# Expert outputs scattered by token into two arrays, read back by plain loads

## The chip, the cores and the metric

The kernel runs on one core of one Trainium2 chip (trn2). The metric is the device time of one execution in microseconds; below, "time" means that.

## The reference, cut to what matters

One decoder layer: projections, a parallel mixer (linear attention and differential attention over a paged cache), an output projection, and then a mixture of experts. The change touches the last part, and one transfer early in the kernel. Each of the 1056 tokens (1024 of the prompt, 32 of the running sequences) picks one of 4 groups and in it two of 8 experts:

```
h = silu(xblk @ w1[ei]) * (xblk @ w3[ei]);  yb = h @ w2[ei]          # per block of 128 rows, ei its expert
contrib = yb[dest] * gate_s[:, None]                                   # gate of that token for that expert
out = zeros.at[tok_s].add(contrib)                                     # two rows for each token
y = h_residual + out
```

All outputs are float32. The three weight matrices of one expert are 2 MB each, and there are 32 experts; one expert gets 66 of the 2112 rows on average.

## The kernel before, in words

The program is a row of blocks. In a block each engine has its own instruction list, and the lists meet only through semaphores; a block ends with all engines at one barrier. `project` (L429 to 1009) makes the projections, `mixers` the attention, `merge_and_route` (L1782 to 2222) the output projection, the second norm and the routing, `experts` (L2227 to 2600) the 32 experts and up to 16 spare blocks for experts with over 128 rows, `combine` (L2604 to 2642) the gated sum and the result.

Every product is made from float32 values split into a high part (ScalarE cast to float32r) and a low part (VectorE difference), three matmuls for each: high by high, low by high, high by low.

**project.** GpSimd first fills 2 KB of each partition with zeros (L613) and, after the second unit of TensorE's work, writes them 8 MB wide over the spare part of the array `ys` in memory (L617). Later its list holds only gathers of the cache. TensorE's units are woven with the turning of the nine x tiles (L640), which wait for VectorE's normed tile `kT` (L890), and that for ScalarE's squares. ScalarE stores a unit's result into one of two staging buffers `st` (L810); before it uses a buffer again it waits until that buffer's store to memory has landed.

**Routing block** (second block of `merge_and_route`, L2155 to 2222). VectorE goes through a long chain of small operations, each waiting for the one before: it finishes the choice of experts, the place of each token in its expert's block, and the block of each choice (`block_of`). For each of the two choices j it builds `whose[j]`, one-hot of the block (L2176, 128x432). TensorE sums `hot` (one-hot of the place, times the token number, L1775) by `whose` over nine token tiles and two choices: 18 matmuls (L2219) whose result, `order[place, block]`, is the token in each place of each block (L2189). Places without a token hold 0. VectorE then computes the two gates of each token (L2191 to 2195) and, before that, `slots` (L2179, L2180), the row of `ys` where each token's result will be.

**Experts.** GpSimd gathers the 128 rows of `order[:, e]` from the normed tokens `xn` (L2390) after it has copied that column into `e_row` (L2387); places without a token fetch row 0. TensorE turns them (L2276), ScalarE and VectorE split them (`e_xh`, `e_xl`). A round e on TensorE: 48 matmuls of w1 and w3 for expert e, then the turning of the rows of e+1, then 24 matmuls of w2 for e-1, then the turning of the hidden rows of e (L2288). On ScalarE: casts of w2 of e-1 and of w1 and w3 of e+1, silu (L2324), the rows of e+1, `keep_y` (copy of the result of e-1 from PSUM to the one buffer `e_y`, L2330), the hidden rows. On VectorE: the low parts of the same weights (L2315, L2309), `times_up` (L2327), the low rows (L2318) and the low hidden rows (L2321). SyncE loads the weights, w1 and w3 in two halves each as soon as VectorE has finished with the half's buffer, and stores `e_y` as 512 KB into `ys` (L2361). So `keep_y` waits for the matmuls of e-1 and for the landing of the store before. The block starts with the gather for expert 0, and with the load of w2 of expert 0 (L2363); w1 and w3 of expert 0 were loaded and cast earlier.

**Combine.** For nine token tiles GpSimd gathers two times 128 rows of `ys` by `slots` into a ring of three pairs of buffers; VectorE adds gate times row twice (L2628, L2631) to the residual `cat`; SyncE stores the tile.

## Time and profile before

| | |
|---|---|
| median of 3 runs | 1903.62 us (1902.86 to 1907.18) |
| span of the profiled execution, first to last instruction | 1898.6 us |
| TensorE busy | 86% of the span, 100% in the middle of the experts |
| DMA, middle of the experts | 16 engines busy all the time, 406 GB/s |
| VectorE, ScalarE, GpSimd busy | 68%, 45%, 20% |

The profile gives no time of its own for that execution beside the span; the median of the runs is 5.0 us above the span, and that is taken as what lies around it. The span divides into `project` (to about 440 us), `mixers` (to about 1060), the output projection (to 1225), the routing block (1225 to 1244), the experts (1246 to 1856) and `combine` (1856 to 1898.6).

### The profile page before, as it was taken

How to read it: one execution, taken by the hardware profiler on the slowest of the kernel's cores; microseconds unless marked ns; L12 is line 12 of the kernel's file. 1: busy time of each engine (PE TensorE's matmuls, PEld its weight loads, DVE VectorE, ACT ScalarE, POOL GpSimd, SP SyncE). 2: the span in 40 equal slices, each digit the busy share in tenths (PEclk: the TensorE clock that was granted, in tenths of full speed). 3: DMA queues.
4: the chain of work that ended last, by engine and by line, in shares of the span. 5: the costliest groups of instructions: out<-in, count | busy, mean ns of one | idle time of the engine just before them, and what ended most of it. 6: DMA issues, size and time to landing. Idle time of an engine off the chain costs nothing. (4 is left out here: it accounts for less than half of the span.)

```text
span 1898.6 us, 37282 instructions
## 1 busy us (share of the span) xinstructions
PE 1635.4 (86%) x15058; PEld 1277.9 (67%) x15058; DVE 1292.4 (68%) x1743; ACT 855.2 (45%) x1358; POOL 383.0 (20%) x353
## 2 busy tenths in 40 slices
PE   6879899999478889688889699659999999999990
PEld 3647676788357777456656488448888888888870
DVE  6447342044668787679885555678898898898854
ACT  5341302132122323243434554337878787787750
POOL 0002122200213333223333000001121112221203
PEclk8989999999568999899999899869999999999995
DMA  9539599713878999999999624069999999999947
GB/s 339 186 112 359 220 347 375 292 50 127 303 263 336 383 352 419 384 344 365 379 369 382 247 89 157 28 240 358 400 410 410 403 410 405 410 409 406 407 183 285
DMA packets 108656, 585.89 MB, mean 309 GB/s; under 512 B 14673, under 2 KB 20081, under 8 KB 55537
## 3 DMA queue, kind: packets, MB, share of 16 engines
q0 software_dynamic: 46608, 304.43, 42.0%
q1 hardware_dynamic: 61920, 279.59, 37.5%
q8 instruction: 101, 1.65, 0.3%
q14 instruction: 27, 0.21, 0.0%
HBM read 538.00 MB, written 45.97 MB: 308 GB/s over the span
## 5 line engine op out<-in xcount | busy, mean ns | idle before, releaser
L2309 DVE TENSOR_TENSOR e_l<-first_w,first_h 128x1024 fp32r<-128x1024 f32 x256 | 294.7, 1218 | 9.7 <-ACT first_h L2306 7.4
L2306 ACT CAST first_h<-first_w 128x1024 fp32r<-128x1024 f32 x248 | 242.9, 1053 | 43.0 <-DMA first_w<-in_w_gate 28.2
L2268 PE MATMUL ps<-first_h,e_xh 128*128 128x512 f32 x512 | 205.4, 401 | 3.6 <-DVE e_xl L2318 3.6
L2269 PE MATMUL ps<-e_l,e_xh 128*128 128x512 f32 x512 | 203.0, 396 | 0.0
L2270 PE MATMUL ps<-first_h,e_xl 128*128 128x512 f32 x512 | 200.9, 392 | 0.0
L644 PE MATMUL ps<-wh,xh 128*128 128x512 f32 (+1 forms) x432 | 183.8, 426 | 6.2 <-DVE wl L879 6.2
L2387 POOL COPY e_row<-order 128x1 uint32 x32 | 81.0, 2530 | 513.8 <-PE ps L2276 417.3
L645 PE MATMUL ps<-wl,xh 128*128 128x512 f32 (+1 forms) x432 | 174.8, 405 | 0.0
L646 PE MATMUL ps<-wh,xl 128*128 128x512 f32 (+1 forms) x432 | 174.6, 404 | 0.0
L2315 DVE TENSOR_TENSOR e_l<-e_w,e_h 128x1024 fp32r<-128x1024 f32 x128 | 148.2, 1220 | 8.1 <-ACT e_h L2312 8.1
L387 DVE STREAM_TRANSPOSE first_w<-first_w 128x2048 f32<-128x2048 f32 x53 | 121.4, 2298 | 6.5 <-DMA first_w<-in_cache_k,rows 6.3
L2312 ACT CAST e_h<-e_w 128x1024 fp32r<-128x1024 f32 x128 | 125.0, 1061 | 0.0
L2268 PEld LDWEIGHTS ps<-first_h,e_xh 128*128 128x128 f32 x512 | 97.4, 190 | 25.8 <-DVE e_xl L2318 2.8
L2270 PEld LDWEIGHTS ps<-first_h,e_xl 128*128 128x128 f32 x512 | 96.9, 189 | 22.0
L2269 PEld LDWEIGHTS ps<-e_l,e_xh 128*128 128x128 f32 x512 | 97.4, 190 | 19.0
L2268 PE MATMUL ps<-e_h,e_hh 128*128 128x512 f32 x256 | 105.0, 410 | 3.4 <-DVE e_l L2315 3.4
L644 PEld LDWEIGHTS ps<-wh,xh 128*128 128x128 f32 (+1 forms) x432 | 80.3, 186 | 39.5 <-issue 15.5
L387 DVE STREAM_TRANSPOSE d_ring<-d_ring 128x2048 f32<-128x2048 f32 x43 | 98.6, 2299 | 10.6 <-DMA d_ring<-in_cache_k,rows 10.4
L2270 PE MATMUL ps<-e_h,e_hl 128*128 128x512 f32 x256 | 102.5, 400 | 0.0
L2269 PE MATMUL ps<-e_l,e_hh 128*128 128x512 f32 x256 | 102.4, 400 | 0.0
L646 PEld LDWEIGHTS ps<-wh,xl 128*128 128x128 f32 (+1 forms) x432 | 80.1, 185 | 24.0 <-issue 2.7
L262 PE MATMUL ps<-first_w,d_qb 128*32 128x128 f32 x1696 | 65.8, 305 | 35.0 <-DVE first_w L387 34.0
(363 smaller groups left out, 3203.6 us busy)
## 6 DMA issues: line engine op xcount, KB each, us to landing
e_w<-in_w_down SPq DMA_DIRECT2D x32, 2048.0 KB, 9.0
first_w<-in_w_up SPq DMA_DIRECT2D x62, 1024.0 KB, 7.9
first_w<-in_w_gate SPq DMA_DIRECT2D x62, 1024.0 KB, 10.9
cat<-in_w_in SPq DMA_DIRECT2D x8, 2048.0 KB, 13.0
ys_d<-e_y SPq DMA_DIRECT2D x32, 512.0 KB, 10.1
ys_d<-cat POOLq DMA_DIRECT2D x1, 8192.0 KB, 32.6
kT<-in_x_prompt SPq DMA_DIRECT2D x8, 512.0 KB, 8.2
first_w<-in_w_out SPq DMA_DIRECT2D x4, 1024.0 KB, 10.5
```

Of the source, the lines that this page charges most:

```text
L387: dve.transpose(self.in_ring((KEYS, b, g)), self.in_ring((KEYS, b, g))).then_inc(self.s_kt, 1)
L644: pe.matmul(out, xh[:, kk, cols_], wh[:, kk, :], start=kk == 0, stop=False)
L645: pe.matmul(out, xh[:, kk, cols_], wl[:, kk, :], start=False, stop=False)
L646: return pe.matmul(out, xl[:, kk, cols_], wh[:, kk, :], start=False, stop=kk == KD - 1)
L2268: pe.matmul(out, high, w_high, start=first, stop=False)
L2269: pe.matmul(out, high, w_low, start=False, stop=False)
L2270: return pe.matmul(out, low, w_high, start=False, stop=last)
L2306: return act.copy(h13[:, :, kk, :], w13[:, :, kk, :])
L2309: return dve.tensor_tensor(l13[:, :, kk, :], w13[:, :, kk, :], h13[:, :, kk, :].bitcast(F32), ALU.subtract)
L2312: return act.copy(h2[:, j, :], w2[:, j, :])
L2315: return dve.tensor_tensor(l2[:, j, :], w2[:, j, :], h2[:, j, :].bitcast(F32), ALU.subtract)
L2387: pool.tensor_copy(row[:], k.order[:, bass.ds(e, 1)]).then_inc(s_row, 1)
```

## The change

- The 8 MB of zeros and the array `ys` are gone.
- The routing block sums token number plus one (`token_of`), so that an empty place is recognized by 0 and gets an index beyond the 1056 rows. It also sums, with 18 more matmuls of 144 columns, the gate of each place (in a high and a low part) and whether the place is its token's later one. From that VectorE makes three index columns for each block (the row to gather, the row in array 0 and the row in array 1, one of the last two beyond the end) and `k.gate`.
- The gather for expert 0 and the load of its w2 are issued inside the routing block.
- `times_up` multiplies by the gate as well. Gathers and scatters skip rows whose index lies beyond the end.
- The result of an expert leaves by two scatters from GpSimd (one for each array) in place of one store from SyncE. GpSimd's list becomes: index copy and gather for e, wait for the scatters of e-4 to have landed, `s_free` (which `keep_y` of e-3 waits for), index copy, wait for `keep_y`, two scatters of e-3.
- `combine` has 18 tiles in SBUF. SyncE issues all 18 loads at once, VectorE adds twice, ScalarE issues the stores.

```diff
@@ project, gpsimd
-                pool.memset(zeros, 0.0).then_inc(s_zero, 1)
-                pool.wait_ge(s_zero, 1)
-                pool.wait_ge(s_acc, 2)
-                spare = k.ys[EXPERTS * BLOCK:(EXPERTS + SPARE) * BLOCK].rearrange("(p b) (j n) -> p (b j) n", p=P, n=W)
-                pool.dma_start(spare, zeros.unsqueeze(1).to_broadcast([P, SPARE * (D // W), W])).then_inc(s_spare, 16)
...
@@ routing block, vector
-                    dve.tensor_tensor(whose[:, j], routing(k, "blocks").unsqueeze(1).to_broadcast([P, T, E + SPARE]),
-                                      block_of[:, j].unsqueeze(2).to_broadcast([P, T, E + SPARE]), ALU.is_equal).then_inc(q_whose, 1)
-                chain.link(dve.scalar_tensor_tensor(out=slot_f[:], in0=block_of[:], scalar=float(BLOCK), in1=shift[:], op0=ALU.mult, op1=ALU.add))
-                dve.tensor_copy(k.slots[:], slot_f[:])
+                    choosing.tt(whose[:, j], routing(k, "blocks").unsqueeze(1).to_broadcast([P, T, B]),
+                                block_of[:, j].unsqueeze(2).to_broadcast([P, T, B]), ALU.is_equal)
+                    dve.tensor_tensor(token_of[:, j], whose[:, j].bitcast(F32), routing(k, "token1").unsqueeze(2).to_broadcast([P, T, B]),
+                                      ALU.mult).then_inc(q_whose, 1)
...
-                dve.tensor_copy(k.order[:], k.ps[:, SUM, 0:E + SPARE])
+                found = k.ps[:, SUM, 0:B]
+                chain.link(dve.tensor_scalar(beyond[:], found, 0.5, float(BEYOND), ALU.is_lt, ALU.mult))
+                dve.scalar_tensor_tensor(out=k.order[:, :, 0], in0=found, scalar=-1.0, in1=beyond[:], op0=ALU.add,
+                                         op1=ALU.add).then_inc(q_order, 1)
+                chain.link(dve.scalar_tensor_tensor(out=base[:], in0=found, scalar=-1.0, in1=beyond[:], op0=ALU.add, op1=ALU.add))
...
+                chain.link(dve.tensor_copy(gate_h[:], gates[:]))
+                choosing.tt(gate_l[:], gates[:], gate_h[:].bitcast(F32), ALU.subtract)
+                for j in range(2):
+                    choosing.tt(later[:, j], block_of[:, j], block_of[:, 1 - j], ALU.is_gt)
+                    dve.tensor_tensor(gate_of[:, j, :, 2], whose[:, j].bitcast(F32), later[:, j].unsqueeze(2).to_broadcast([P, T, B]), ALU.mult)
+                    for n, part in enumerate((gate_h, gate_l)):
+                        ins = dve.tensor_tensor(gate_of[:, j, :, n], whose[:, j].bitcast(F32),
+                                                part[:, j].bitcast(F32).unsqueeze(2).to_broadcast([P, T, B]), ALU.mult)
+                    ins.then_inc(q_gate, 1)
+                dve.wait_ge(q_gs, 1)
+                chain.link(dve.tensor_copy(k.gate[:], k.ps[:, GATE, 0:B]))
...
+            @block.sync
...
+                sp.dma_start(k.w2[:], io["w_down"][0, 0].rearrange("(p j) n -> p j n", j=DE // P)).then_inc(k.s_w2, 16)
+            @block.gpsimd
+                pool.memset(k.x[:], 0.0).then_inc(q_zero, 1)
+                pool.wait_ge(q_order, 1)
+                pool.tensor_copy(k.x_row[:], k.order[:, 0, 0:1]).then_inc(q_row, 1)
+                pool.indirect_dma_start(out=k.x[:], out_offset=None, in_=k.xn,
+                                        in_offset=bass.IndirectOffsetOnAxis(ap=k.x_row[:], axis=0),
+                                        bounds_check=TOKENS - 1, oob_is_err=False).then_inc(k.s_x, 16)
...
@@ routing block, tensor
+                for j in range(2):
+                    pe.wait_ge(q_gate, j + 1)
+                    for i in range(T):
+                        mm = pe.matmul(k.ps[:, GATE, 0:3 * B], hot[0:n, j, i, :], gate_of[0:n, j, i].rearrange("p a b -> p (a b)"),
+                                       start=j + i == 0, stop=j == 1 and i == T - 1)
+                mm.then_inc(q_gs, 1)
@@ experts, gpsimd
+                with pool.Fori(4, E) as e:
+                    pool.wait_ge(s_xt, e + 1)
+                    pool.tensor_copy(row[:], k.order[:, bass.ds(e, 1), 0]).then_inc(s_row, 1)
+                    pool.wait_ge(s_row, e)
+                    pool.sem_inc(s_gp, 1)
+                    gather_rows(pool, row[:], s_x)
+                    pool.wait_ge(s_out, 32 * (e - 3))
+                    pool.sem_inc(s_free, 1)
+                    pool.tensor_copy(y_row[:], k.order[:, bass.ds(e - 3, 1), 1:3].rearrange("p a b -> p (a b)")).then_inc(s_y_row, 1)
+                    pool.wait_ge(s_y_row, e - 2)
+                    pool.wait_ge(s_yk, e - 1)
+                    pool.sem_inc(s_gp, 1)
+                    scatter_rows(pool, s_out)
@@ experts, scalar and vector
-                    act.wait_ge(s_ys, e * 16)
+                    act.wait_ge(s_free, e)
...
                 for kk in range(KD):
                     dve.wait_ge(s_hi, kk + 1)
                     low13(dve, kk).then_inc(s_lo, 1)
-                dve.wait_ge(s_xh, 1)
-                low_rows(dve).then_inc(s_xl, 1)
+                    if kk == 1:
+                        dve.wait_ge(s_xh, 1)
+                        low_rows(dve).then_inc(s_xl, 1)
@@ combine
+            @block.sync
+                for i in range(TILES):
+                    for j in range(2):
+                        sp.dma_start(y[0:rows_of(i), i, j, :], k.parts[j][tokens_of(i)]).then_inc(s_y[i], 16)
+            @block.vector
+                for i in range(TILES):
+                    dve.wait_ge(s_y[i], 32)
+                    dve.tensor_tensor(h, y[0:n, i, 0, :], h, ALU.add).then_inc(s_half, 1)
...
+            @block.scalar
+                for i in range(TILES):
+                    act.wait_ge(s_add, i + 1)
+                    act.dma_start(to, k.h[0:rows_of(i), ORDER[i], :]).then_inc(s_out, 16)
```

## Rows read from the trace of the kernel before

**Rows 1.** Page: busy time, share of the span and instructions of each engine.
```profile
PE 1635.4 (86%) x15058; PEld 1277.9 (67%) x15058; DVE 1292.4 (68%) x1743; ACT 855.2 (45%) x1358; POOL 383.0 (20%) x353
```

**Rows 2.** Stretches: span, busy of PE, PEld, DVE, ACT, POOL; PEclk, DMA share, GB/s.
```profile
1180.00:1250.00 70.00, 43.77 (x231) 33.18 (x229) 47.50 (x170) 16.73 (x28) 1.76 (x2) 0.76 0.10 38
1450.00:1550.00 100.00, 100.00 (x468) 82.69 (x467) 90.58 (x85) 78.41 (x88) 16.38 (x12) 1.00 1.00 406
1860.00:1898.00 38.00, 0.00 (x0) 0.00 (x0) 23.01 (x18) 0.00 (x0) 15.77 (x16) 0.50 0.89 331
```

**Rows 3.** Waits, 1300 to 1790 us: who for whom, us in total, times, longest.
```profile
ACT first_h L2306 <- DMA first_w<-in_w_gate: 25.7, 22, 2.3
PE ps L2268 <- DVE e_xl L2318: 0.5, 1, 0.5
```

**Rows 4.** Timeline, project, ScalarE and TensorE: start, us, instruction, idle before.
```profile
70.66 0.59 ACT L810 COPY st<-ps 128x512 f32<-128x512 f32 x1 [3.40 <-DMA v_d<-st]
74.29 1.16 PE L640 MATMUL ps<-ident,kT 128*128 128x128 f32 x8 [2.12 <-DVE kT L890]
85.48 1.33 PE L640 MATMUL ps<-ident,kT 128*128 128x128 f32 x8 [4.46 <-DVE kT L890]
```

**Rows 5.** Tile ys_d: landings of its 33 transfers (zeros the longest).
```profile
DMA to landing us min/median/max: 2.6/9.8/32.6
```

**Rows 6.** Timeline, routing block and the first VectorE run of the experts.
```profile
1239.76 0.61 DVE L2176 TENSOR_TENSOR r_whose<-r_consts,r_block_of 128x432 fp32r<-128x432 f32 x1
1238.32 4.40 PE L2219 MATMUL ps<-r_whose,r_hot 128*128 128x48 f32 x18 [4.43 <-DVE r_whose L2176]
1242.76 0.21 DVE L2189 CAST order<-ps 128x48 uint32<-128x48 f32 x1
1245.79 9.17 DVE L2309 TENSOR_TENSOR e_l<-first_w,first_h 128x1024 fp32r<-128x1024 f32 x8 [1.86 <-POOLq L2380]
```

**Rows 7.** Timeline, first two rounds of the experts, TensorE and ScalarE.
```profile
1255.21 1.97 PE L2276 MATMUL ps<-ident,e_x 128*128 128x128 f32 x8 [12.48 <-DMA e_x<-xn_d,e_row]
1259.54 0.79 PE L2268 MATMUL ps<-first_h,e_xh 128*128 128x512 f32 x1 [2.36 <-DVE e_xl L2318]
1272.91 1.04 ACT L2306 CAST first_h<-first_w 128x1024 fp32r<-128x1024 f32 x1 [0.34 <-PE ps L2270]
1278.17 0.79 PE L2268 MATMUL ps<-first_h,e_xh 128*128 128x512 f32 x1 [0.78 <-DVE e_xl L2318]
```

**Rows 8.** Timeline, one round in the middle: VectorE, GpSimd, ScalarE.
```profile
1503.41 9.17 DVE L2309 TENSOR_TENSOR e_l<-first_w,first_h 128x1024 fp32r<-128x1024 f32 x8
1508.91 3.72 POOL L2387 COPY e_row<-order 128x1 uint32 x1 [14.97 <-PE ps L2276]
1513.41 0.96 POOL L2390 DMA_INDIRECT e_x<-xn_d,e_row  x1 [0.79 <-POOL e_row L2387]
1514.38 1.01 ACT L2330 COPY e_y<-ps 128x1024 f32<-128x1024 f32 x1 [2.29 <-PE ps L2270]
```

**Rows 9.** GpSimd's loop by line: ns min/median/max, first and last start in us.
```profile
L2387 POOL COPY e_row<-order x32: 182/3714/3722, 1246.5 to 1797.1; 128x1 uint32 x32
L2385 POOLq COMPARE_BRANCH  x32: 40/45/59, 1247.7 to 1801.5; - x32
L2390 POOL DMA_INDIRECT e_x<-xn_d,e_row x32: 956/958/1157, 1247.9 to 1801.6; - x32
DMA to landing us min/median/max: 7.3/9.2/10.2
```

**Rows 10.** Timeline, end of the experts and start of combine.
```profile
1850.14 1.01 ACT L2330 COPY e_y<-ps 128x1024 f32<-128x1024 f32 x1 [7.22 <-PE ps L2270]
1851.24 0.34 SPq L2361 DMA_DIRECT2D ys_d<-e_y  x1
1856.74 0.94 POOL L2619 DMA_INDIRECT c_y<-ys_d,slots  x1 [54.18 <-PEq L2611]
```

**Rows 11.** Timeline, end of combine.
```profile
1896.29 0.34 SPq L2639 DMA_DIRECT2D out_y_sample<-cat  x1
```

More of the change, by code:

```diff
@@ L1774, in places @@
             for j in range(2):
-                dve.tensor_scalar(self.hot[:, j, i, :], routing(k, "places"), self.shift[:, j, i:i + 1], routing(k, "token")[:, i:i + 1],
-                                  ALU.is_equal, ALU.mult)
+                dve.tensor_scalar(self.hot[:, j, i, :], routing(k, "places"), self.shift[:, j, i:i + 1], None, ALU.is_equal)
 def merge_and_route(nc, k, io):
@@ new lines, in _ @@
+                dve.wait_ge(q_gs, 1)
+                chain.link(dve.tensor_copy(k.gate[:], k.ps[:, GATE, 0:B]))
+                choosing.tt(k.gate[:], k.gate[:], k.ps[:, GATE, B:2 * B], ALU.add)
+                chain.link(dve.tensor_scalar(final[:], k.ps[:, GATE, 2 * B:3 * B], float(BEYOND), None, ALU.mult))
+                choosing.tt(k.order[:, :, 1], base[:], final[:], ALU.add)
+                chain.link(dve.tensor_scalar(final[:], final[:], -1.0, float(BEYOND), ALU.mult, ALU.add))
+                choosing.tt(k.order[:, :, 2], base[:], final[:], ALU.add)
@@ L2368, in _ @@
                     load13(e + 2)
-                    store(e - 1)
-                for e in (E - 2, E - 1):
-                    load2(e)
-                    store(e - 1)
-                store(E - 1)
-                sp.wait_ge(s_ys, 16 * (E + 1))
+                load2(E - 2)
+                load2(E - 1)
             @block.gpsimd
@@ L2701, in build @@
         mixing.close()
+        k.parts = [nc.dram_tensor(f"part{j}_d", (TOKENS, D), F32, kind="Internal").ap() for j in range(2)]
         k.xn = nc.dram_tensor("xn_d", (TOKENS, D), F32, kind="Internal").ap()
```

165 lines of the change are left out of this document (87 added, 78 removed).

## The prediction

> **What bounds the kernel now.** I read the busy times first, then stretches of some tens of microseconds, then the waits of the expert stage, and last the timeline around every place that the diff touches. TensorE is busy 86% of the span [rows 1], but that is a mean. In the middle of the experts the stretch shows both TensorE and the DMA engines full: 100.00 of 100 us at a granted clock of 1.00 (2.4 GHz), and a DMA share of 1.00 at 406 GB/s [rows 2]. Which of the two is the limit is read from the waits: in 490 us TensorE waited once for anything, 0.5 us for VectorE, while ScalarE's waits for weights, 22 of them and up to 2.3 us long, reached nobody [rows 3]. So a round is 72 matmuls of 512 columns and 12 turnings at TensorE's own pace, 18.0 us by GpSimd's gathers ((1801.6 - 1247.9)/31 = 17.9 with the short first ones [rows 9]). Traffic that is saved there buys at most those 0.5 us. Outside the rounds TensorE idles: the routing block (DMA share 0.10) is a chain on VectorE, and combine (DMA share 0.89, 331 GB/s) is transfers [rows 2]. What the change is worth is decided at five places.
>
> **1. The zeros, -2.1 us.** In project ScalarE waits 3.40 us for the store of `v_d` before it may use the staging buffer [rows 4]; that store stands behind 8 MB of zeros that take 32.6 us to land [rows 5]. Without them it has landed before ScalarE asks. ScalarE's next work is the squares of the next x tile, for which TensorE then waits 2.12 us; this goes. The 1.3 us beyond it don't come through, as the next turning (4.46 us idle) follows VectorE's page rows, which start behind the low part of the tile before, and so move by 2.1 us, not by 3.4 [rows 4]. Everything later waits for other engines' work, not for a clock, so I carry -2.1 to the end. Bounds: 0, if the weights issued just before the store hold it as long, and -3.4.
>
> **2. The routing block, +10.2 us until the experts start.** VectorE: two more products of 128x432 at 0.61 us delay the token sum by 1.3 us, so `order` comes at 1244.1 in place of 1242.76. Two more operations on 48 columns take 0.4 us; the five gate operations take what they took (1245.79 - 1242.76 - 1.86 = 1.2 us). Then come new ones: four small operations at 0.2 us and six products of 432 columns at about 0.55 us (0.61 with overlap), 4.1 us. Behind the first three products TensorE can begin 18 matmuls; the 18 of before took 4.40 us with 48 columns [rows 6]. With 144 columns the trace has no such matmul at this clock; I take 0.25 us each, 4.5 us, which end some 2.9 us after the last product. Six small operations on the sums, 1.3 us. Together 1.3 + 0.4 + 4.1 + 2.9 + 1.3 = 10.0, with the issue gaps 10.2: the first VectorE run starts at T = 1256.0 and not at 1245.79. Bounds of the matmuls: 0.24 us (the weights alone set the pace) and 0.48 us, +4 us.
>
> **3. The first rounds, -5.4 us of that come back.** The gather for expert 0 is issued at about 1245 beside the gate work and has at most the 7 to 10 us of a landing [rows 9], so the rows lie there at T. Before, TensorE turned them at 1255.21 and started the first round 4.33 us later [rows 7]; after it turns at T and starts at T + 4.4 = 1260.4 in place of 1259.54. This is nearly the whole delay hidden, but something else is late next: the weights of expert 1. They go into the buffer that VectorE frees with its low parts, and those start at T, are interrupted by the low rows until T + 4.4, and free the first half at T + 6.7 and the second at T + 11.3 (9.17/8 = 1.15 us each [rows 6]). Each half is 2.1 MB: 5.2 us at 406 GB/s and 1.3 us beside (512 KB land in 2.6 us at best [rows 5], 1.3 of it data). So the halves land at T + 13.3 and T + 18.5. ScalarE's four last casts at 1.04 us start their last at T + 21.7, and from the last cast to the start of round 1 it was 1278.17 - 1272.91 = 5.26 us [rows 7]. Round 1 starts at T + 27.0 = 1283.0: +4.8 us for parts 2 and 3 together. Before, that cast was released by TensorE; after, by the DMA. Bounds: +3 (halves at 430 GB/s, matmuls at 0.24) and +9 (matmuls at 0.48).
>
> **4. The rounds, -0.5 us.** What is moved: the store leaves SyncE's queue (nothing there waited behind it but weights whose own waits come later), and GpSimd's list gets in each round two index copies, one gather, two scatters and three waits. The wait that can hurt is `s_free`, behind which `keep_y` stands on ScalarE, behind it the hidden rows, and behind these VectorE's whole next run. In the shown round GpSimd's index copy lasts until VectorE's run has ended (1503.41 + 9.17 = 1512.58, the copy ends at 1512.63); the gather is executed at 1513.41 to 1514.37, and `keep_y` starts at 1514.38 because the matmuls end there [rows 8]. If `s_free` came only after the gather it would be late by 0.2 us or so. But GpSimd's sequencer doesn't stand at the gather: the loop's branch behind it was issued at 1247.7 and 1801.5, before the gathers began at 1247.9 and 1801.6 [rows 9]. So `s_free` is sent at about 1513.3, a microsecond early, provided that the scatters before have landed. The second scatter starts near 1517 + 18 n; gathers land 7.3 to 10.2 us after their issue [rows 9], and there are 14 us. The gate inside `times_up` needs the same pass over the same tile. Skipped rows lighten the DMA engines, which ends the one wait of 0.5 us: 4.33 MB in place of 8.39 MB go to and from the rows of the 32 experts beside 201 MB of weights. Bounds: -1.5 and +8 (the second rival).
>
> **5. End of the experts and combine, +2.1 and -6.1 us.** The last `keep_y` ends at 1851.15 and the store, issued at 1851.24, lands after 2.6 us at 1853.84 [rows 5, 10]. Now GpSimd issues two scatters: the second begins 0.3 + 1.24 us later, takes 0.94 us to issue (as a gather does [rows 10]), and lands 2.3 us after that, 1855.9. Bounds: +0.7 and, with the 7.3 us of a gather, +6. Combine: its DMA work is 2112 rows of 4 KB in and 1056 out, 12.98 MB, 32.0 us at 406 GB/s. Before, it took 42.4 us from its start (about 1856.2, 0.5 before the first gather [rows 10]) to the end of the sample store (1896.29 + 1.9 and a barrier, 1898.6 [rows 11]). After, loads flow from 0.85 us on, a tile (1.05 MB) in 2.54 us; VectorE needs 2.5 us for two plain adds at 1.15 to 1.22; from 7.3 us on the stores take every second packet, so that a tile comes each 3.8 us. I followed the nine tiles: the last full tile has landed after 29.3 us, VectorE ends at 34.4, the last store at 36.3. That is -6.1. Bounds: -9 (loads first, 33.3 us) and 0 (the mix at 331 GB/s [rows 2] needs 39.2 us and the same end).
>
> **Sum.** -2.1 + 4.8 - 0.5 + 2.1 - 6.1 = -1.8. The profiled span 1898.6 becomes 1896.8; with the 5.0 us by which the median of the runs stands above it, 1901.8. A measurement of this kernel can tell some 0.2%, 3.8 us, from no change, so 1899.8 to 1907.4 is "no change".
>
> **The rivals.**
> - Combine and the tail do better (25%): the stores get less than half of the engines, loads finish in 23 us, and combine ends near its pure transfer time, -9 in place of -6.1, and the scatters land as fast as a store did (+0.7). Sum -6.1, 1897.5. For it: before, the landing of loads, not VectorE, was what combine waited for. Against it: nothing in the trace says that a store queue yields.
> - `s_free` late (slower, 15%): place, GpSimd's list between gather and `keep_y`. If the semaphore goes out only when the gather has been executed, `keep_y` starts 0.2 to 0.4 us late, and as VectorE's run then ends that much later, the next copy does too: each starved round is longer by it. The median copy takes 3.71 us, so at least half of them are starved in this way [rows 9]; with lighter traffic I take 24 of 28. 24 x 0.3 = +7, 1909. It decides from 1.80 us behind VectorE's run on; a bounds check that makes a gather longer adds its own length then. Against it: the early branch.
> - Scatters starved by VectorE (3%): if descriptors wait out VectorE's run as the index copy does, the second scatter, which meets the run of 13.7 us (w2, then w1 and w3), is issued at the next run's end and lands 7 to 9 us later; `keep_y` waits 8 us in each of 28 rounds, 2125 us. Against it: gathers that fell inside such a run (the first one, 1247.9 [rows 6, 9]) took at most 1.157 us for 0.956.
> - The rows saved don't matter and nothing else moves (2%): 1903.6.
>
> **How the numbers follow.** The forecast has 55%, its own range 1896 to 1907. Faster by over 0.2% (below 1899.8): the first rival and 0.13 of the forecast's share, 0.38 (0.25 + 0.13). No change: the rest of the forecast's share and the last rival, 0.42. Slower: the two slow rivals and the end of the forecast's share, 0.20. The range 1893 to 1911 takes in the first two rivals and the bounds of single terms; what it leaves out is several bounds on one side at once, and the third rival.
>
> **What would show it.** Right: TensorE's first turn of the experts at 1254 (1256.0 - 2.1) and round 1 at about 1281, ScalarE's casts for expert 1 released by the DMA; `keep_y` still released by TensorE, rounds of 18.0; the last add 34 us after combine starts. Wrong: `keep_y` released by GpSimd; a routing block that grows by 14 us or by 6; in project the wait for `v_d` still there; a combine whose DMA share stays under 0.9.

## The result, and the profile after

The changed kernel takes 1921.91 us (median of 4 runs, 1918.86 to 1922.30), the kernel before in the same measurement 1903.24 us (1900.43 to 1907.18): a ratio of 1.0098 with a 95% interval of 1.0074 to 1.0122, 18.7 us slower. Forecast were 1901.8 and a range of 1893 to 1911. The profiled execution has a span of 1920.0 us. The time of each run lies 1.8 to 2.0 us above its own span (1921.95 us for this one). So some 3 of the 5.0 us that were taken as lying around the span of before were the distance of a short execution from the median.

The stages by the ends of the blocks and the starts of `keep_y`, both from the timelines of the two profiles (rounded one by one; by its barrier, `project` of before ends at 482 us, not at about 440):

| stage | before, us | after, us | difference | forecast |
|---|---|---|---|---|
| project | 482.0 | 477.7 | -4.3 | -2.1 |
| mixers | 581.1 | 589.4 | +8.4 | 0 |
| output projection | 162.4 | 161.7 | -0.7 | 0 |
| routing block | 18.9 | 29.0 | +10.0 | +10.2 |
| its end to the first `keep_y` | 52.9 | 50.3 | -2.6 | -5.4 |
| first to last `keep_y` | 552.9 | 558.1 | +5.2 | -0.5 |
| start of the last `keep_y` to the end | 48.5 | 53.9 | +5.4 | -4.0 |
| sum | 1898.6 | 1920.0 | +21.4 | -1.8 |

The first three rows, +3.4 together, hold no answer. Over the 18 profiles of this study (these two and the 16 experiments) the mixers took between 579.9 and 592.4 us, and among the changed kernels alone, all with one and the same mixers' code, between 579.9 and 589.4. The profile of before with its 581.1 was a short one; the profiles of its five variants, with the same mixers' code, have 586.0 to 592.4. The last four rows vary far less among profiles of like kernels, and they sum to +18.0, nearly the 18.7 of the medians. So the loss lies in them: in the start of the experts, in the rounds and behind the last expert.

The page's busy times and three stretches after (span, busy of TensorE, its weight loads, VectorE, ScalarE, GpSimd; granted clock, DMA share, GB/s), to be read beside [rows 1, 2]:

```profile
PE 1648.5 (86%) x15076; PEld 1282.7 (67%) x15076; DVE 1298.4 (68%) x1761; ACT 854.9 (45%) x1358; POOL 444.8 (23%) x430
```

```profile
1180.00:1250.00 70.00, 47.96 (x250) 36.53 (x248) 47.58 (x179) 18.46 (x32) 2.24 (x3) 0.79 0.13 49
1450.00:1550.00 100.00, 100.00 (x462) 81.76 (x461) 88.14 (x83) 77.07 (x86) 31.82 (x30) 1.00 0.96 375
1882.00:1920.00 38.00, 0.00 (x0) 0.00 (x0) 21.93 (x18) 0.00 (x0) 0.00 (x0) 0.50 0.88 342
```

In the middle of the experts TensorE is still busy all the time at a granted clock of 1.00, with 462 matmuls in 100 us where 468 stood before: it waits for nothing and yet is slower. The waits of the same stretch as [rows 3] (who for whom, us in total, times, longest) say the same, and that `keep_y` is still released by TensorE each time, never by GpSimd:

```profile
ACT y_rows L2376 <- PE ps L2315: 78.5, 27, 4.0
ACT first_h L2351 <- DMA first_w<-in_w_gate: 24.8, 22, 2.5
PE ps L2313 <- DVE e_xl L2363: 0.5, 1, 0.5
```

The start of the experts after, from the timeline (start, us, engine, line, instruction, idle before and its releaser), beside [rows 6, 7]:

```profile
1259.26 1.94 PE L2321 MATMUL ps<-ident,x_rows 128*128 128x128 f32 x8 [3.38 <-PEq L2721]
1259.38 2.36 DVE L2354 TENSOR_TENSOR e_l<-first_w,first_h 128x1024 fp32r<-128x1024 f32 x2 [2.04 <-POOLq L2425]
1263.57 0.80 PE L2313 MATMUL ps<-first_h,e_xh 128*128 128x512 f32 x1 [2.36 <-DVE e_xl L2363]
1265.90 0.33 SPq L2405 DMA_DIRECT2D first_w<-in_w_up  x1
...
1270.41 0.33 SPq L2405 DMA_DIRECT2D first_w<-in_w_up  x1
...
1273.54 3.91 ACT L2351 CAST first_h<-first_w 128x1024 fp32r<-128x1024 f32 x4 [11.28 <-DMA first_w<-in_w_gate]
...
1280.41 3.89 ACT L2351 CAST first_h<-first_w 128x1024 fp32r<-128x1024 f32 x4 [2.96 <-DMA first_w<-in_w_gate]
...
1288.51 0.79 PE L2313 MATMUL ps<-first_h,e_xh 128*128 128x512 f32 x1 [0.34 <-DVE e_xl L2363]
```

TensorE turns the rows of expert 0 as soon as the block begins and starts the first round 4.2 us after VectorE's first run, T = 1259.38. ScalarE's casts for expert 1 (`first_h` is the high part of the weights, `e_xh` that of the rows) wait for the DMA, and round 1 starts at T + 29.1.

The end of the experts after, first from the timelines of ScalarE, GpSimd, SyncE and VectorE, then two rows of the list of the instructions that belong to the block's own line (its barrier): engine, what, how many, shortest, median and longest in ns, first and last start in us.

```profile
1866.09 1.01 ACT L2376 COPY y_rows<-ps 128x1024 f32<-128x1024 f32 x1 [5.77 <-PE ps L2315]
1869.22 0.97 POOL L2384 DMA_INDIRECT part_d<-y_rows,e_y_row  x1 [0.30 <-issue]
1882.19 14.20 SPq L2687 DMA_DIRECT2D c_y<-part_d  x18
1912.75 1.23 DVE L2695 TENSOR_TENSOR cat<-c_y,cat 128x1024 f32<-128x1024 f32 x1 [1.97 <-DMA c_y<-part_d]
1916.39 1.21 DVE L2697 TENSOR_TENSOR cat<-c_y,cat 32x1024 f32<-32x1024 f32 x1
```

```profile
L2397 POOLq COMPARE_BRANCH  x1: 38/38/38, 1872.5 to 1872.5; - x1
L2397 POOLq DRAIN  x1: 7821/7821/7821, 1872.6 to 1872.6; - x1
```

The last scatter has landed by 1872.5. Combine's first load is issued at 1882.2. Between the two lies a drain of GpSimd of 7.82 us, which ends the block and for which all engines wait at the barrier. The same list for the kernel before has a drain too, a longer one, but 50 us early, as the last gather of that kernel is issued at 1801.6 [rows 9] and GpSimd has nothing to do behind it:

```profile
L2342 POOLq DRAIN  x1: 10296/10296/10296, 1801.5 to 1801.5; - x1
```

A drain counts as no busy time. The busy share of GpSimd, the waits and the groups by line show nothing of GpSimd between 1870.2 and the end; the list by the block's line does.

### The profile page after: what moved, and what is told of

Read it like the earlier page. It is cut to its first block and busy times, and to the rows that moved or that the text cites. A ratio compares the mean times of both kernels' runs of the same rounds, so it can differ in the third digit from the quotient of the medians.

```text
span 1920.0 us, 37559 instructions
## 1 busy us (share of the span) xinstructions
PE 1648.5 (86%) x15076; PEld 1282.7 (67%) x15076; DVE 1298.4 (68%) x1761; ACT 854.9 (45%) x1358; POOL 444.8 (23%) x430
## 3 DMA queue, kind: packets, MB, share of 16 engines
q10 hardware_dynamic: 1200, 4.33, 0.6%
## 5 line engine op out<-in xcount | busy, mean ns | idle before, releaser
L2351 ACT CAST first_h<-first_w 128x1024 fp32r<-128x1024 f32 x248 | 242.5, 1056 | 46.2 <-DMA first_w<-in_w_gate 41.7
L2315 PE MATMUL ps<-first_h,e_xl 128*128 128x512 f32 x512 | 204.9, 400 | 0.0
L2360 DVE TENSOR_TENSOR e_l<-w,e_h 128x1024 fp32r<-128x1024 f32 x128 | 148.2, 1219 | 8.1 <-ACT e_h L2357 8.1
L2357 ACT CAST e_h<-w 128x1024 fp32r<-128x1024 f32 x128 | 124.9, 1060 | 0.0
L2441 POOL COPY x_row<-order 128x1 uint32 x28 | 70.6, 2520 | 230.6 <-PE ps L2321 230.6
L388 DVE STREAM_TRANSPOSE d_ring<-d_ring 128x2048 f32<-128x2048 f32 x43 | 98.6, 2299 | 10.5 <-DMA d_ring<-in_cache_k,rows 10.3
L2384 POOL DMA_INDIRECT part_d<-y_rows,e_y_row x64 | 75.9, 1186 | 110.4 <-ACT y_rows L2376 100.6
```

The lines of the kernel that those rows point to most:

```text
L388: dve.transpose(self.in_ring((KEYS, b, g)), self.in_ring((KEYS, b, g))).then_inc(self.s_kt, 1)
L2315: return pe.matmul(out, low, w_high, start=False, stop=last)
L2351: return act.copy(h13[:, :, kk, :], w13[:, :, kk, :])
L2357: return act.copy(h2[:, j, :], w2[:, j, :])
L2360: return dve.tensor_tensor(l2[:, j, :], w2[:, j, :], h2[:, j, :].bitcast(F32), ALU.subtract)
L2384: pool.indirect_dma_start(out=k.parts[j], out_offset=bass.IndirectOffsetOnAxis(ap=y_row[:, j:j + 1], axis=0), in_=y[:], in_offset=None, bo ...
```

## The experiments

Below, "pitch" is the mean distance between the starts of neighbouring matmuls of w1 and w3 in the rounds (those between 0.20 and 0.26 us, on the timeline of TensorE), and a round is the distance between two turnings of rows. Before: 0.2298 us and 17.99 us; after: 0.2348 and 18.22. For w2 the pitch is 0.2335 in both.

**Without the drain, first try (a_nodrain).** The block of the experts ends without GpSimd's drain.

```diff
-        with nc.Block() as block:
+        with nc.Block(no_gpsimd_drain=True) as block:
```

> The changed kernel, with the experts' main block ended without GpSimd's drain; nothing else differs. Drain theory: in the changed kernel the last scatters have landed at 1872.47, GpSimd's drain at the block's end then lasts from 1872.63 for 7.82 us, and the first load of combine is issued at 1882.19; in the kernel before the drain of that block began at 1801.52, 50 us early, and cost nothing. Without it the first load comes 7.8 us earlier and the time falls by 7.8, to about 1914. Rival (the drain only sits where the engine would wait anyway, for the spare block's and combine's barriers): the next block's drain takes the 7.8 us instead, no change, 1921.9. The rounds stay at 18.22 us by either.

Measured: 1919.64 us (1915.43 to 1922.66, ratio 1.0076, 1.0051 to 1.0100); from the last `keep_y` to the end 54.2 us, as with the drain. The rival was right. The drain only moved to the next block end:

```profile
L2574 POOLq DRAIN  x1: 7821/7821/7821, 1868.8 to 1868.8; - x1
```

**Without the drain at both block ends (a_nodrain2).** The same edit also in the block for spare experts.

> The changed kernel with GpSimd's drain left out at the end of both of the experts' blocks, the main one and the one for spare blocks behind it. With the first alone left out the drain of 7.82 us came at the end of the second, 1868.77, and combine started as late as before. Theory (a drain costs 7.82 us once after the last indirect transfers, at the next block end that has one, and is hidden only where the other engines are still busy; combine's own drain comes beside its 37 us of transfers): the first load of combine comes about 7.8 us earlier after the last scatter's landing, from the start of the last keep_y to the end it takes 46 us and not 53.9, and the time is 1914. Rival (what the drain waits for is work of GpSimd that delays the loads themselves): 53.9 again, 1921.9.

Measured: 1908.87 us (1904.45 to 1914.36, ratio 1.0019, 1.0009 to 1.0030); from the last `keep_y` to the end 45.7 us in place of 53.9. The drain, again of 7.82 us, now begins with combine and lies beside its loads (list by the line of combine's block, then the timeline):

```profile
L2682 POOLq DRAIN  x1: 7821/7821/7821, 1869.8 to 1869.8; - x1
```

```profile
1869.86 5.37 SPq L2687 DMA_DIRECT2D c_y<-part_d  x11
```

It is shown, then, that some 8 us of the tail are this drain (it lasts 7.82, and this tail is 8.2 shorter), and that GpSimd pays it once behind its last indirect transfers, at the first block end that has one: in the changed kernel the two block ends behind that one have drains of 0.05 us. 8.2 of the 13 us by which the median fell are in this stage; the rest is in the early stages and in how the executions differ.

**The address of a tile (a_h13_32 and b_h13_0).** A pad of 32 bytes before the tile of the high weights of w1 and w3, in either kernel.

```diff
+        k.held.enter_context(nc.sbuf_tensor("h13_pad", [P, 8], F32, side="right"))
         k.first_h13 = k.held.enter_context(nc.sbuf_tensor("first_h13", [P, 2, KD, DE], F32R, side="right"))
```

> The changed kernel with 32 bytes of padding in front of the tile of the high weights of w1 and w3, so that its address is 32 and not 0 modulo 64, as in the kernel before; no instruction differs. Address theory: a round lasted 17.99 us before and 18.22 after, all of it in the matmuls of w1 and w3 (mean pitch 0.2297 us before, 0.2347 after, w2 0.2336 in both), and the tiles whose matmuls have the longer pitch are those that begin at 0 modulo 64. So the pitch falls to 0.230, a round to 18.0, and the time by 0.23 x 30 = 7 us, to 1915. Rival 1 (the longer pitch comes from what GpSimd does beside it, two scatters and their descriptors in each round): pitch 0.2347, 18.22, 1921.9. Rival 2 (the pitch falls into one of two rhythms by the moment at which a run starts): either value, and the same in all rounds only by chance.

> The kernel before with 32 bytes of padding in front of the same tile, so that its address is 0 and not 32 modulo 64; no instruction differs. Address theory: pitch of the matmuls of w1 and w3 0.235 instead of 0.2297, rounds of 18.2 instead of 17.99, the time up by 7 us, to 1910. Rivals (GpSimd's work, or the moment of the start): rounds of 17.99, 1903.

Measured: a_h13_32 1913.35 us (1910.93 to 1919.49, ratio 1.0051, 1.0032 to 1.0071), pitch 0.2315, rounds of 18.07; b_h13_0 1908.42 us (1904.77 to 1917.34, ratio 1.0024, 1.0005 to 1.0044), pitch 0.2333, rounds of 18.16. So 32 bytes move TensorE's pace in both kernels, and in the direction forecast: from 18.22 to 18.07 and from 17.99 to 18.16. The groups of one kind of these matmuls between 1400 and 1600 us show it (count, busy us, mean ns of one), in the order before, b_h13_0, after, a_h13_32:

```profile
L2270 PE MATMUL ps<-first_h,e_xl 128*128 128x512 f32 x176 | 68.8, 391 | 0.0
```

```profile
L2271 PE MATMUL ps<-first_h,e_xl 128*128 128x512 f32 x176 | 70.0, 398 | 0.0
L2271 PE MATMUL ps<-e_h,e_hl 128*128 128x512 f32 x88 | 34.9, 396 | 0.0
```

```profile
L2315 PE MATMUL ps<-first_h,e_xl 128*128 128x512 f32 x176 | 70.0, 398 | 0.0
L2315 PE MATMUL ps<-e_h,e_hl 128*128 128x512 f32 x88 | 34.9, 396 | 0.0
```

```profile
L2316 PE MATMUL ps<-first_h,e_xl 128*128 128x512 f32 x178 | 69.9, 393 | 0.0
L2316 PE MATMUL ps<-e_h,e_hl 128*128 128x512 f32 x88 | 34.8, 396 | 0.0
```

The matmuls that are shown, on the moved tile, change most, from 391 to 398 ns and from 398 to 393, and those of w2 stay at 396. The other two kinds of w1 and w3 shift less: those on the low tile, which did not move, from 394 to 396 and from 397 to 394, and high by high from 398 to 398 and from 402 to 400 (a profile models the ends of matmuls; the pitch goes by starts). No instruction and no wait differs. That GpSimd's new work does it is excluded as the whole cause, as b_h13_0 has none of it. The trace of the changed kernel says the same: the run of matmuls of round 1, which ends before the first scatter of the kernel is issued, has the longer pitch already (19 distances in 4.47 us, 0.235 each; first and last of them, then that scatter):

```profile
1296.65 0.40 PE L2314 MATMUL ps<-e_l,e_xh 128*128 128x512 f32 x1
1301.12 0.40 PE L2315 MATMUL ps<-first_h,e_xl 128*128 128x512 f32 x1
1309.95 1.02 POOL L2384 DMA_INDIRECT part_d<-y_rows,e_y_row  x1 [5.00 <-ACT y_rows L2376]
```

**All weight tiles at 32 modulo 64 (a_all32 and b_all32).** Pads of 32 bytes before the low tile of w1 and w3 and behind the tiles of w2 (in a_all32 also the one above).

```diff
+        sb("e_pad0", [P, 8])
         h13, l13 = k.first_h13, sb("e_l13", [P, 2, KD, DE], F32R)
...
+        sb("e_pad1", [P, 8])
         xh, xl = sb("e_xh", [P, KD, P], F32R), sb("e_xl", [P, KD, P], F32R)
```

> The changed kernel with all four tiles of weights that TensorE reads in the rounds (high and low of w1 and w3, high and low of w2) at 32 modulo 64, by pads of 32 bytes; the tiles of rows and hidden rows stay at 32 modulo 64; no instruction differs. With the high tile of w1 and w3 alone the pitch was 0.2315 us (0.2347 before) and the rounds 18.07 (18.22). Address theory: matmuls on tiles at 32 modulo 64 are the faster ones, so w2's pitch falls from 0.2337 to about 0.229 and w1's and w3's to the same; a round lasts 48 x 0.002 + 24 x 0.004 = 0.2 us less, 17.9, and the time is 0.33 x 30 = 10 us below the changed kernel's, 1912. Rival (one high tile at 32 and one low tile at 0 is what helps, two operands apart): rounds of 18.07 or longer.

> The kernel before with the three tiles that are not yet there (low of w1 and w3, high and low of w2) at 32 modulo 64 too; no instruction differs. Address theory: 17.8 us a round in place of 17.99, 5 us less, 1898, as long as the DMA engines, full in the middle of these rounds, can follow. Rival 1 (high and low tiles apart are what helps): 18.0 or longer, 1904 or more. Rival 2 (the DMA engines set the rounds from here on): the pitch falls, but TensorE waits for weights and the time stays at 1903.

Measured: a_all32 1914.41 us (1913.08 to 1915.06, ratio 1.0044, 1.0028 to 1.0061), pitch 0.2306, rounds of 18.05; b_all32 1905.70 us (1899.71 to 1911.31, ratio 1.0003, 0.9988 to 1.0019), pitch 0.2296, rounds of 18.00. The theory as stated fell. The pitch of w2 stayed at 0.2335 in both, and that of w1 and w3 hardly moved. So it is not simply that a tile at 32 modulo 64 is read faster.

**The layout of before modulo 256 (a_same256).** Pads of 224 and 128 bytes, so that all tiles that TensorE reads in the rounds stand as in the kernel before, modulo 256.

> The changed kernel with all the tiles that TensorE reads in the rounds at the addresses of the kernel before modulo 256 (w1 and w3 high 224, low 128; w2 128; rows and hidden rows 160), by pads of 224 and 128 bytes; no instruction differs. So far 32 bytes under the high tile alone took w1's and w3's pitch from 0.2348 to 0.2315 us here and from 0.2298 to 0.2333 in the kernel before, while w2's stayed at 0.2335 at either address. If addresses are all that differs between the two kernels' rounds: pitch 0.230, rounds of 17.99 where nothing is late, 31 x 0.23 = 7 us less than the changed kernel, 1914. Rival (a part comes from what else the change added to a round, two scatters and a heavier list on GpSimd): 0.2315 or so, rounds of 18.07, 1916.

Measured: 1918.02 us (1909.58 to 1921.44, ratio 1.0070, 1.0050 to 1.0090). Pitch 0.2332 and rounds of 18.17 in 27 of 29 rounds, and 0.2293 in the two others; the rounds are neither at the one nor at the other expected value. But the first two runs, which end before the first scatter is issued at 1303.0 us and are not among the 29, have 0.229, the value expected from the addresses. So one layout can have two rhythms, and here the scatters, or what else differs behind the second run, may decide between them; no run separates that. The kernel before has nearly the same pair the other way round: 0.2298 in all rounds but one, and 0.2334 in the one that starts at 1478 us, with no wait of TensorE beside it. A run of matmuls falls into one of a few rhythms, then, and stays in it for all 48.

**Does the start of a run decide on the rhythm? (b_turn1, b_turn2, a_turn1, a_turn2)** One or two blocks of hidden rows are turned twice, ahead of each run of w1's and w3's matmuls.

```diff
-            for j in range(HB):
+            for j in (0,) + tuple(range(HB)):             # turn2: (0, 1) + tuple(range(HB))
                 mm = pe.transpose(k.ps[:, 4, j * P:(j + 1) * P], hk[:, j, :], ident)
```

> The kernel before with one more turning of a block of hidden rows (the first block turned twice, same result) ahead of each run of w1's and w3's matmuls; no address differs. Rhythm theory: the 48 matmuls fall into one of several rhythms by what the run meets at its start, and the addresses only shift which one; then the pitch, 0.2298 before, can come out as 0.2333 in all rounds with an unchanged layout. Address theory: the pitch stays at 0.2298 and a round is 0.11 us longer by the extra turning, 18.1.

> As b_turn1 with two more turnings. Rhythm theory: the pitch can differ from that of the kernel before and of b_turn1. Address theory: 0.2298, a round 0.22 us longer, 18.2.

> The changed kernel with one more turning of a block of hidden rows ahead of each run of w1's and w3's matmuls; no address differs. Rhythm theory: the pitch, 0.2348 in the changed kernel, can come out as 0.230 to 0.232. Address theory: 0.2348, a round 0.11 us longer, 18.33.

> As a_turn1 with two more turnings. Rhythm theory: the pitch can differ from that of the changed kernel and of a_turn1. Address theory: 0.2348, rounds of 18.44.

Measured, one run each: 1911.95, 1909.51, 1917.62 and 1927.58 us beside 1903.29 for the kernel before. The pitch did not move: 0.2297 in both of the first, 0.2347 in both of the others. Rounds of 18.11, 18.23, 18.34 and 18.46, longer by 0.12 us for each turning, as the address theory has it. So a run that starts 0.12 or 0.23 us later keeps its pace; what takes a single round into another rhythm stays open. And 0.12 us of work more on TensorE is 0.12 us more of the round: in either kernel TensorE is the bound.

**The zeros again (a_zeros).** The 8 MB are written as before, into an array that nobody reads.

```diff
+                pool.memset(zeros, 0.0).then_inc(s_zero, 1)
+                pool.wait_ge(s_zero, 1)
+                pool.wait_ge(s_acc, 2)
+                pool.dma_start(spare, zeros.unsqueeze(1).to_broadcast([P, SPARE * (D // W), W])).then_inc(s_spare, 16)
                 pool.wait_ge(s_rows, 2)
```

> The changed kernel with the 8 MB of zeros written again, in the same place of GpSimd's list, into an array that nobody reads. In the profiles the end of project lies 4.3 us earlier without the zeros, and the end of the mixers 4.0 us later. If the zeros are the cause of the first and the second is chance of one execution: project ends 4.3 us later than in the changed kernel, the mixers take what they took in either, and the time is up by 4, to 1926. Rival (what project gains the mixers lose, since they wait for something that does not move): the same time, 1922, with project 4 us longer and the mixers 4 to 8 us shorter.

Measured: 1921.84 us (1920.91 to 1922.28, ratio 1.0086, 1.0059 to 1.0113), the same as without the zeros (1921.91), as far as four runs of each can tell. Neither theory was right: project took 478.2 us and not 477.7, and the mixers 588.3. The wait for `v_d` is back, and so is TensorE's; the second turning is 2.0 us later than in the changed kernel (first the timeline of a_zeros, then that of the changed kernel):

```profile
70.74 0.59 ACT L811 COPY st<-ps 128x512 f32<-128x512 f32 x1 [3.53 <-DMA v_d<-st]
...
74.37 1.17 PE L641 MATMUL ps<-ident,kT 128*128 128x128 f32 x8 [2.26 <-DVE kT L891]
...
85.58 1.69 PE L641 MATMUL ps<-ident,kT 128*128 128x128 f32 x8 [2.91 <-DVE kT L891]
```

```profile
83.55 1.97 PE L633 MATMUL ps<-ident,kT 128*128 128x128 f32 x8 [4.47 <-DVE kT L883]
```

Between 112 and 120 us the distance shrinks from 1.9 to 0.6 us. TensorE waits for nothing there in either kernel, but its granted clock differs: in the changed kernel the matmuls of w that begin at 112.05 keep a distance of 0.43 us, the lower of the two levels (1.2 GHz), until 117.3, and in a_zeros those that begin at 113.92 until 116.6, and then 0.23 (2.4 GHz). In both, matmuls of q on 32 partitions stand ahead of them. Stretches from 112 to 118 us (span, busy of the engines, granted clock, DMA share, GB/s), the changed kernel and a_zeros:

```profile
112.00:118.00 6.00, 6.00 (x16) 4.71 (x16) 2.50 (x4) 2.28 (x4) 2.14 (x2) 0.53 0.43 138
112.00:118.00 6.00, 6.00 (x18) 3.98 (x18) 2.76 (x6) 1.65 (x3) 2.13 (x2) 0.72 0.16 23
```

So in this pair TensorE gives back most of the step in longer time at the lower clock. At the end of project the distance is 0.5 us. Whether something is left on average stays open: `project` ends at 477.7 to 482.0 us (mean 479.9) in the six profiles of the kernel before and its variants, at 475.9 to 479.3 (mean 477.9) in the eleven of the changed kernel and its variants without the zeros, and a_zeros, with 478.3, fits either.

**The weights of expert 1 in quarters (a_quarters).**

```diff
-                load13(1)
+                for quarter in range(4):
+                    part = slice(KD // 4 * quarter, KD // 4 * (quarter + 1))
+                    sp.wait_ge(s_lo, KD // 4 * (quarter + 1))
+                    sp.dma_start(w13[:, 0, part], W1[1][:, part]).then_inc(s_w13[quarter // 2], 16)
+                    sp.dma_start(w13[:, 1, part], W3[1][:, part]).then_inc(s_w13[quarter // 2], 16)
```

> The changed kernel with w1 and w3 of expert 1 loaded in four quarters, each as soon as VectorE has freed it, in place of two halves; all else as it is. In the changed kernel the halves are issued 6.5 and 11.0 us after the start T of VectorE's first run (1259.38) and have landed at T + 14.2 and T + 21.0, and round 1 starts at T + 29.1. Theory (these loads set the start of round 1, and DMA stands idle until T + 6.5): the first quarter is issued at T + 2.4, the last lands by about T + 15, the last cast is then released by TensorE, and round 1 starts near T + 23: 5 to 6 us gained, 1916. Rival (the start of round 1 hangs on TensorE's first round and the turnings): T + 29, 1921.9.

Measured: 1915.21 us (1911.89 to 1921.83, ratio 1.0061, 1.0038 to 1.0084). Round 1 starts at T + 26.7, 2.4 us earlier, half of what was expected (timeline, T = 1249.37):

```profile
1249.37 2.36 DVE L2354 TENSOR_TENSOR e_l<-first_w,first_h 128x1024 fp32r<-128x1024 f32 x2 [1.92 <-PEq L2723]
...
1260.83 0.50 SPq L2417 DMA_DIRECT2D first_w<-in_w_gate  x1
...
1268.00 3.89 ACT L2351 CAST first_h<-first_w 128x1024 fp32r<-128x1024 f32 x4 [1.19 <-DMA first_w<-in_w_gate]
...
1276.10 0.79 PE L2313 MATMUL ps<-first_h,e_xh 128*128 128x512 f32 x1 [0.34 <-DVE e_xl L2363]
```

So the loads do set the start of round 1, and the last cast is still released by the DMA. The last quarter, 1 MB with at most 1 MB ahead of it, took 7.2 us to land: pieces of 4 KB moved at 328 GB/s between 1258 and 1264 us with a DMA share of 0.98, where the halves' pieces of 8 KB moved at 378 with 0.96. The median fell by more than those 2.4 us; in the profile the rest lies ahead of the experts, as the mixers took 579.9 us.

**Places dealt to all partitions (a_all32_spread).** On top of a_all32, the order in which an expert's tokens take the 128 places.

```diff
-    put("places", row * np.arange(BLOCK)[None])
+    put("places", row * (2 * (np.arange(BLOCK) % 64) + np.arange(BLOCK) // 64)[None])
```

> The kernel a_all32 (the changed kernel with its weight tiles at 32 modulo 64) with the places of an expert's tokens dealt to the partitions in turn, one to the lower 64 and one to the upper 64, in place of the first 66 or so partitions; one constant differs. In a_all32 a round lasts 18.05 us where nothing is late, but 8 of 29 rounds lasted 18.5 to 19.1, and ScalarE waited 26 times for weights, 34.9 us in all, with the DMA engines busy 95% of the time at 373 GB/s. Theory (gathered and scattered rows of the lower partitions go through half of the DMA engines, which are then as full as before while the others have time to spare, and weights are late when the fuller half is done): the late rounds go, ScalarE waits less, rounds of 18.05 throughout, 3 to 5 us less than a_all32, 1910. Rival (the weights are late for another reason, or the engines are not dealt by partition): as a_all32, 1914, with late rounds.

Measured: 1911.26 us (1905.58 to 1917.24, ratio 1.0032, 1.0014 to 1.0049). Six rounds of a_all32 (not eight, as the expectation says) lasted over 18.5 us, and all its rounds together 4.8 us more than 18.05 each; here it is one round and 1.1 us. ScalarE's waits for weights between 1320 and 1850 us, a_all32 and then this kernel:

```profile
ACT first_h L2354 <- DMA first_w<-in_w_gate: 34.9, 26, 2.4
```

```profile
ACT first_h L2354 <- DMA first_w<-in_w_gate: 21.2, 23, 2.4
```

Late rounds differ between executions, and with one profile of each the 3.7 us are not proven; nor do the medians, 1914.41 and 1911.26 us with runs up to 1917.24, settle it. The profiles fit the rule of the Trainium skill ("DMA: Bandwidth & Descriptors", section "The descriptor swizzle") that was weighed in the prediction, by which rows in the lower partitions load half of the engines, but no row shows single engines.

**Before with nine pairs of buffers in combine (b_ring9).** The ring of three goes, and GpSimd's gathers wait for no addition.

> The kernel before with nine pairs of buffers in place of three in combine, so that GpSimd's gathers wait for no addition; all else as it is. It asks how much of the faster combine of the changed kernel needs the plain transfers. From the end of the experts' blocks to the end, combine took 42.6 us before and 37.8 in the changed kernel. If it was the ring of three that kept the DMA engines idle: 38 us, 1900. If it is the gathers (18 at a pitch of 1.24 us on GpSimd, 128 rows of 4 KB each): 42, 1904.

Measured: 1902.73 us (1898.93 to 1906.97, ratio 0.9986, 0.9972 to 1.0000). Combine takes 41.5 us in place of 42.6; the DMA share of 42 us of it is 0.81 at 309 GB/s, no better than with the ring (0.84 at 309):

```profile
1863.00:1905.00 42.00, 0.00 (x0) 0.00 (x0) 22.93 (x18) 0.00 (x0) 17.48 (x18) 0.50 0.81 309
```

So the room alone does not bring the 37.8 us of the changed kernel. What does is left to the other things that changed in combine, and no run separates them: plain loads that SyncE issues at once, plain adds (21.9 us of VectorE in place of 23.0), and stores from ScalarE.

**All edits together (a_best).**

> The changed kernel with all the edits together: weight tiles at 32 modulo 64, no drain of GpSimd at the ends of the experts' two blocks, the weights of expert 1 in quarters, places dealt to both halves of the partitions. The sum of what each gave or should give by its own profile: 8.2 of the drains, 2.7 of the quarters, 3 of the tiles, 3 to 5 of the places, from 1921.9: 1904, the same as the kernel before (1903 to 1905 so far). If one of the causes is not what it is taken for, its share is missing.

Measured: 1902.23 us (1897.09 to 1906.81, ratio 0.9982, 0.9965 to 0.9999). From the end of the routing block to the first `keep_y` 47.3 us, rounds of 18.05, from the last `keep_y` to the end 46.4 us. It takes back what the change had lost, and stands 0.18% (0.01 to 0.35) below the kernel before, less than the 0.2% that a measurement was said to tell.

## Why the prediction was wrong, by its steps

The forecast was no change; the kernel became slower by 18.7 us. Four of its steps missed, all in the same direction, so that errors did not cancel. The largest miss, 9.4 us, is half of the loss and lies in part 5.

- **Part 5, end of the experts and combine: -4.0 forecast, +5.4 measured.** The step that failed is one that the sum does not have. The two scatters cost 2.7 us more than the store (2.1 forecast: the second began as late as 2.1 us after `keep_y`), and combine went from 42.6 to 37.8 us, -4.8 (-6.1 forecast; its last full tile landed 30.6 us after the first load's issue, not 29.3, and of the prediction's own signs of being wrong a DMA share under 0.9 came, 0.88). But the sum let combine begin when the last scatter had landed, as it had begun when the last store had landed. The work had moved from SyncE to GpSimd, and the end of GpSimd's list with it: from 1801.5, where its drain of 10.3 us lay beside 50 us of the other engines' work, to 1872.6, where nothing hides 7.82 us. That GpSimd drains at a block's end stood in the trace of before. The range's bound of +6 was put on the landing, not on the block's end.
- **Part 4, the rounds: -0.5 forecast, +5.2 measured.** The two rivals of this part did not happen. `keep_y` is released by TensorE in 27 of 27 rows, so `s_free` is early, as the branch had suggested; and the scatters' issue took 0.97 to 1.42 us, so VectorE's runs don't starve them. What happened was in no list: TensorE's pace of w1 and w3, 0.2298 us before, became 0.2348. "TensorE's own pace, 18.0 us", was taken for a constant of the work. It depends on where the tiles lie in SBUF, which the change moved: 32 bytes under one tile give back 0.0033 of the 0.0050 us. For the rest no run shows the cause. The part's figures for the traffic, 4.33 and 8.39 MB, are a quarter of what moves: 32 gathers and 32 stores of 512 KB are 33.6 MB before, and 2112 rows of 4 KB both ways 17.3 MB after. With the weights that is 7.3 and 6.8 MB in a round of 17.99 and 18.22 us, as the stretches have it: 406 GB/s before and 375 after. No term of the sum rests on the wrong figures.
- **Part 3, the first rounds: -5.4 forecast, -2.6 measured.** Its start held: first round at T + 4.2 (T + 4.4 forecast), first half of the weights issued at T + 6.5 and second at T + 11.0 (6.7 and 11.3). The mechanism held too, casts released by the DMA. The term that was mis-sized is the landing: T + 14.2 and T + 21.0 in place of T + 13.3 and T + 18.5, so that the second half took 10.0 us from its issue and not 7.2; why is open. Round 1 came at T + 29.1 in place of T + 27.0.
- **Part 1, the zeros: -2.1 forecast, 0 measured.** The step in project is as it was worked out, 2.0 us at the second turning. That it carries to the end is what failed: 0.5 us was left at the end of project, and 0.07 in the medians, of which four runs each can't tell 2 us for certain. "Everything later waits for other engines' work, not for a clock" was an argument without a row, and the rows of a_zeros speak against it: between 112 and 118 us TensorE's granted clock was 0.53 in the changed kernel and 0.72 with the zeros.
- **Part 2, the routing block: +10.2 forecast, +10.0 measured.** This step stands: the six products, 18 matmuls (4.72 us, 4.5 forecast) and their small operations, each by the row of a like one.

The rule of the Trainium skill ("DMA: Bandwidth & Descriptors", section "The descriptor swizzle") that was weighed against part 4 asked for -0.7 in place of -1.8. That the time came out on its side is no evidence for it, as what was missed lay elsewhere. The run with the dealt places fits it, with 3.7 us less in late rounds, not proven.

The two rivals on the slow side, at 15% and 3%, had the wrong mechanism, so that "slower", given 20%, came true by other causes than were priced. No rival had the class of what came: a cost that is there in the kernel before, and hidden.

## What to carry to other kernels

When work moves from one queue to another, move the end of that queue's list too: list the instructions of each block's own line, with the drains, and ask which of them were hidden only by how early they came. A stage that is bound by an engine has a pace, and a change that moves tiles in memory may change the pace without a wait anywhere; compare the mean of one matmul group by group before looking for stalls. A gain early in a kernel may be given back by TensorE's clock, so follow it to the end in the rows before carrying it into a sum. And give no difference below the spread of the single executions to a cause: here the mixers alone differ by 12 us between profiles of the same code.

## What the runs showed of the hardware

- GpSimd's drain behind its scatters took 7.82 us in each of the twelve profiles of the changed kernel and its variants (7.81 to 7.82), although the scatters had landed 0.2 to 1.4 us before it began in the eight that show the landing. It is not the time of a transfer, then; what GpSimd does in it no row shows.
- A shift of a tile by 32 bytes changed the pitch of fp32r matmuls of 512 columns by 0.0033 to 0.0035 us (1.5%), in runs of 48 that keep one rhythm: 0.2298, 0.2306, 0.2315, 0.2333 and 0.2348 us were seen, each constant over nearly all rounds of a kernel. Which layout gives which is left open, and so is what else can set the rhythm; neither 32 modulo 64 nor the layout modulo 256 explains it.
- GpSimd's small copy of an index column still lasted up to 3.5 us beside VectorE's runs in the rounds' loop (3.72 before [rows 8, 9]) and once, behind it, 5.68, while the issue of a scatter, which also runs beside them, took at most 1.42 us in the changed kernel.
